# Hybrid decoder block: attention masks, the attention transpose and the weight buffers done in another way

### Which function is being tuned?

```python
h = rms_norm(x, norm1_g) * (1.0 + sc1) + sh1
proj = h @ w_in + b_in                       # 1024 -> 2304
q, k, v, gb, gc, xs = split(proj)            # 512, 128, 128, 512, 512, 512
q, k = rope(q), rope(k)
# softmax over a window of 128 keys (own block of 128 and the one before it,
# band 0 <= diff < 128) and one learned sink per head
y_attn = sliding_window_attention(q, k, v, sinks)
y_conv = gc * causal_dwconv3(gb * xs, conv_w)
y = concat([rms_norm(y_attn, g_attn), rms_norm(y_conv, g_conv)])
x = x + g1 * (y @ w_o)
h = rms_norm(x, norm2_g) * (1.0 + sc2) + sh2
gate, val = split(h @ w_up)                  # 1024 -> 2 x 2816
f = silu(causal_dwconv3(gate, fw, fb)) * val
x = x + g2 * (f @ w_down)                    # 2816 -> 1024
out = rms_norm(x, final_norm_g)
```

### What does the change do?

- The mask matmul is dropped. `maskb` holds 1 and 0, and VectorE applies it after the exponential, to both key groups at once: `min(p, 3e38) * mask` on 128x1024 bf16.
- A step `u` is now a query block and a key block (`kb`, 0 the one before, 1 the own one); it computes the scores of both key groups, one after the other, from partitions 0 to 63 and 64 to 127 into banks 5 and 6.
- Exponential in stage 0, mask in stage 1, values in stage 3 (1 before), normalization in stage 4 (2), square in stage 5 (3), scaling in stage 6 (5).
- The 4 TensorE transposes per query block and their copy by ScalarE become one DMA transpose from `ynb` to `yTa`, issued by SP. The output projection waits for it, and `ynb` is written again only after it.
- `wsi` and `wdn` have 3 buffers. `ca_rep`, used at the start alone, lies in `wdn[2]`.
- The rounds of the attention take more of the list, it starts earlier (0.62 of the FFN's rounds, 0.66 before), and a gap stands between it and the output projection.

```diff
-NWI = 2
+NWI = 3
 NWU = 3
-NWD = 2
+NWD = 3
...
     for t in range(14):
-        yield ("att", t), 1.6
+        yield ("att", t), 2.2
+    yield ("gap", 0), 5.0
     for t in range(11):
         yield ("wo", t), 2.2
...
-SPANS = [(("tab", "n1", "t1", "win"), 0.02, 0.63), (("att", "wo", "t2"), 0.66, 0.94)]
+SPANS = [(("tab", "n1", "t1", "win"), 0.02, 0.63), (("att", "gap", "wo", "t2"), 0.62, 0.95)]
...
-        ca_rep = sb("ca_rep", [128, 8, 128], BF16)
+        ca_rep = wdn[2][:].rearrange("p j n -> p (j n)")[:, 0:1024].rearrange("p (k m) -> p k m", k=8)
...
         def tensor_program(e):
...
-                        if stage == 0:
-                            q.wait_ge(dv_rope, 15 * c + 15)
+                        if stage == 0 and (c, u) != (0, 0):
+                            kb = u % 2
                             q.wait_ge(dv_v, 4 * c + 4)
-                            for ki, kb in enumerate(kbs(c, u)):
-                                bank, before = att_bank(c, ("sc", 2 * u + ki))
-                                if before is not None:
-                                    q.wait_ge(*before)
-                                ksl, kcol = kv_src(c, qb, kb)
-                                e.matmul(ps[bank][:, :], lhsT=kr[ksl][64 * g:64 * g + 64, kcol * 128:(kcol + 1) * 128],
-                                         rhs=qr[64 * g:64 * g + 64, :, qb * 128:(qb + 1) * 128], start=True, stop=False)
-                                e.matmul(ps[bank][:, :], lhsT=ident_b[:], rhs=maskb[0 if kb == "cur" else 1][:],
-                                         start=False, stop=True).then_inc(pe_sc, 1)
-                        elif stage == 1:
-                            n = len(kbs(c, u))
-                            q.wait_ge(ac_exp, exps(c, u) + n)
+                            q.wait_ge(ac_exp, exps(c, u))
+                            ksl, kcol = kv_src(c, qb, kb)
+                            for kg in range(2):
+                                e.matmul(ps[5 + kg][:, :],
+                                         lhsT=kr[ksl][64 * kg:64 * kg + 64, kcol * 128:(kcol + 1) * 128],
+                                         rhs=qr[64 * kg:64 * kg + 64, :, qb * 128:(qb + 1) * 128], start=True,
+                                         stop=True).then_inc(pe_sc, 1)
+                        elif stage == 3:
+                            q.wait_ge(dv_mk, masked(c, 2 * qb + 1))
...
-                        elif stage == 6 and g == 1:
-                            bank, before = att_bank(c, ("yt", qb))
-                            q.wait_ge(dv_yn, 4 * c + qb + 1)
-                            q.wait_ge(*before)
-                            for j in range(4):
-                                ins = e.transpose(psb[bank][:, j * 128:(j + 1) * 128], ynb[qb % 2][:, j * 128:(j + 1) * 128],
-                                                  ident_b[:])
-                            ins.then_inc(pe_yt, 1)
                 elif kind == "wo":
...
-                    q.wait_ge(ac_yev, 4 * c + 4)
+                    for s in range(2):
+                        q.wait_ge(d_yt[s], 16 * (2 * c + 2))
...
         def vector_program(e):
...
-                                scalar1=-1.0, scalar2=30000.0, op0=ALU.add, op1=ALU.mult)
+                                scalar1=1.0, scalar2=None, op0=ALU.mult)
...
-                        if stage == 2:
+                        if stage == 1 and (c, u) != (0, 0):
+                            kb = u % 2
+                            q.wait_ge(ac_exp, exps(c, u) + 2)
+                            at = qb % 2 * 4 + 2 * kb
+                            pair = px[:, at:at + 2, :]
+                            e.scalar_tensor_tensor(out=pair, in0=pair, scalar=3.0e38,
+                                                   in1=maskb[1 - kb][:].unsqueeze(1).broadcast_to([128, 2, T]),
+                                                   op0=ALU.min, op1=ALU.mult).then_inc(dv_mk, 1)
+                        elif stage == 4:
...
-                        elif stage == 5 and g == 1:
+                        elif stage == 6 and g == 1:
                             i = sK * 4 + qb
                             q.wait_ge(gp_r["at"], 4 * c + qb + 1)
-                            q.wait_ge(pe_yt, 4 * c + qb - 1)
+                            q.wait_ge(d_yt[qb % 2], 16 * (2 * c + qb // 2))
...
         def sync_program(e):
...
+                if kind == "att" and t >= 7 and t % 2 == 1:
+                    qb = (t - 7) // 2
+                    q.wait_ge(dv_yn, 4 * c + qb + 1)
+                    q.wait_ge(pe_win, 21 * c + 21)
+                    e.dma_start(out=yTa[:, :, qb * 128:(qb + 1) * 128], in_=ynb[qb % 2][:],
+                                transpose=True).then_inc(d_yt[qb % 2], 16)
```

More of the change, by code:

```diff
@@ L287, in build_nc @@
         d_pos0 = sem("d_pos0")
+        d_yt = [sem(f"d_yt{i}") for i in range(2)]
         d_pos = sem("d_pos")
@@ L301, in build_nc @@
         pe_pv = sem("pe_pv")
-        pe_yt = sem("pe_yt")
         pe_wo = sem("pe_wo")
@@ L317, in build_nc @@
         ac_exp = sem("ac_exp")
-        ac_yev = sem("ac_yev")
         ac_g = sem("ac_g")
@@ L334, in build_nc @@
         dv_ya = sem("dv_ya")
+        dv_mk = sem("dv_mk")
         dv_yn = sem("dv_yn")
@@ L376, in staged @@
                 q.wait_ge(d_su[i % NWU], 16 * (i // NWU))
-            elif kind == "dn" and i >= NWD:
+            elif kind == "dn" and i < NWD:
+                q.wait_ge(pe_ada, 24)
+            elif kind == "dn":
                 run0, b0 = divmod(i - NWD, NB)
@@ L396, in build_nc @@
                 sq_at["fn", c, t] = len(sq_at) + 1
-            elif kind == "att" and t >= 4 and t % 2 == 0 and t <= 10:
-                sq_at["at", c, t // 2 - 2] = len(sq_at) + 1
+            elif kind == "att" and t >= 6 and t % 2 == 0 and t <= 12:
+                sq_at["at", c, t // 2 - 3] = len(sq_at) + 1
         def ring_loads(n, first, ring):
@@ L405, in xs, with kbs, exps, masked @@
             return (4 * c + tt) % NX
[L407 to L413, removed]
+        def kbs(c, qb):
+            return [1] if c == 0 and qb == 0 else [0, 1]
+        def exps(c, r):
+            return max(16 * c + 2 * r - 2, 0)
+        def masked(c, r):
+            return 8 * c + r
         def kv_src(c, qb, kb):
-            if kb == "cur":
+            if kb == 1:
                 return c % 2, qb
@@ L420, in kv_src @@
             return 1 - c % 2, 3
[L422 to L447, removed]
         def win_evicted(c, a):
@@ L564, in tensor_program @@
                             po = ps[OB[g]][:, 0:260].rearrange("p (h d) -> p h d", h=4)
+                            kk = kbs(c, qb)
                             for i in range(4):
-                                for ki, kb in enumerate(kbs(c, u)):
+                                for kb in kk:
                                     vsl, vt = kv_src(c, qb, kb)
-                                    ins = e.matmul(po[:, i, :], lhsT=pT[(2 * u + ki) % 8][:, i * 128:(i + 1) * 128],
-                                                   rhs=Vaug[vsl][:, vt, g, :], start=ki == 0, stop=ki == n - 1)
+                                    ins = e.matmul(po[:, i, :], lhsT=pT[qb % 2 * 4 + 2 * kb + g][:, i * 128:(i + 1) * 128],
+                                                   rhs=Vaug[vsl][:, vt, g, :], start=kb == kk[0], stop=kb == 1)
                             ins.then_inc(pe_pv, 1)
-                        elif stage == 6 and g == 1:
-                            bank, before = att_bank(c, ("yt", qb))
-                            q.wait_ge(dv_yn, 4 * c + qb + 1)
-                            q.wait_ge(*before)
-                            for j in range(4):
-                                ins = e.transpose(psb[bank][:, j * 128:(j + 1) * 128], ynb[qb % 2][:, j * 128:(j + 1) * 128],
-                                                  ident_b[:])
-                            ins.then_inc(pe_yt, 1)
                 elif kind == "wo":
@@ L729, in scalar_program @@
                         qb, g = divmod(u, 2)
[L730 to L734, removed]
+                        if stage == 0 and (c, u) != (0, 0):
+                            for kg in range(2):
+                                q.wait_ge(pe_sc, exps(c, u) + kg + 1)
+                                q.wait_ge(pe_pv, 8 * c + 2 * qb - 2)
                                 q.wait_ge(pe_ss, c + 1)
-                                e.activation(out=pT[(2 * u + ki) % 8], in_=ps[bank][:, :], func=AF.Exp,
+                                e.activation(out=pT[qb % 2 * 4 + 2 * (u % 2) + kg], in_=ps[5 + kg][:, :], func=AF.Exp,
                                              scale=0.125).then_inc(ac_exp, 1)
-                        elif stage == 3 and g == 1:
+                        elif stage == 5 and g == 1:
                             q.wait_ge(dv_ya, 8 * c + u + 1)
                             square("at", c, qb, yat[qb % 2][:], 512)
[L741 to L746, removed]
```

(6 more changed lines are left out.)

### Where does the old version spend its time?

One profiled execution on the slowest core, in us unless ns is written; L12 is line 12 of the kernel. 1 busy time (PEld: TensorE's weight loads), 2 busy tenths in 40 slices (PEclk: granted clock), 3 DMA queues, 4 the chain that ended last, 5 costly groups with the idle time before them and its releaser, 6 DMA issues.

```text
span 3191.2 us, 48925 instructions; the slowest of 8 cores (3175.8 to 3191.2 us)
## 1 busy us (share of the span) xinstructions
PE 2900.2 (91%) x15321; PEld 1359.1 (43%) x15620; DVE 1712.3 (54%) x3595; ACT 1359.9 (43%) x2174; POOL 376.2 (12%) x788
## 2 busy tenths in 40 slices
PE   2567889999999999999999999999999999999996
PEld 1233334444444444444444444444444444444442
DVE  2634656465565646546564654656465454646453
ACT  3254434444544344454434435443443544344331
POOL 0010120201002020101102010110202011020101
PEclk9778999999999999999999999999999999999998
DMA  8967764444434444443543444344344434444334
GB/s 244 298 200 241 247 203 152 142 146 137 151 129 156 151 146 146 146 143 124 168 150 133 147 138 145 121 165 155 133 152 135 146 129 159 149 140 152 109 129 139
DMA packets 219340, 502.22 MB, mean 157 GB/s; under 512 B 16144, under 2 KB 125712, under 8 KB 215120
## 3 DMA queue, kind: packets, MB, share of 16 engines
q1 hardware_dynamic: 195120, 412.30, 39.8%
q0 software_dynamic: 23968, 86.78, 7.4%
HBM read 443.45 MB, written 55.57 MB: 156 GB/s over the span
## 4 chain that ended last, share of the span: by engine, by line
PE 78%; DMA 12%; issue 4%; ACT 3%; DVE 2%; SPq 1%; POOL 0%; DVEq 0%; ACTq 0%; another core or an unknown queue 0%; POOLq 0%
PE ps L610 17%; PE ps L621 16%; PE ps L641 15%; PE ps L521 14%; PE ps L592 7%; DMA sb_wdn<-wdn_bf 4%; DMA sb_wsu<-ws_bf 3%; PE ps L553 2%; PE ps L555 2%; PE ps L568 1%; PE ps L498 1%; DMA sb_fT<-ada_w 1%; DMA ws_bf<-sb_wsi 1%; DMA sb_wsi<-ws_bf 1%; DMA sb_fT<-w_o 1%
## 5 line engine op out<-in xcount | busy, mean ns | idle before, releaser
L610 PE MATMUL ps<-sb_hTf,sb_wsu 128*128 128x512 bf16 x2744 | 662.2, 383 | 49.6 <-DMA sb_wsu<-ws_bf 24.8
L641 PE MATMUL ps<-sb_wdn,sb_fT 128*128 128x512 bf16 x2742 | 667.8, 382 | 43.3 <-DMA sb_wdn<-wdn_bf 38.3
L621 PE MATMUL ps<-sb_hTf,sb_wsu 128*128 128x512 bf16 x2766 | 660.2, 380 | 2.9
L521 PE MATMUL ps<-sb_hTm,sb_wsi 128*128 128x512 bf16 x2123 | 504.5, 384 | 28.5 <-DMA sb_wsi<-ws_bf 14.4
L976 DVE SCALAR_TENSOR_TENSOR sb_a1b<-ps,sb_fcw,sb_a1b 128x511 f32<-128x511 f32 x352 | 263.1, 747 | 470.2 <-ACT sb_a1b L757 470.0
L610 PEld LDWEIGHTS ps<-sb_hTf,sb_wsu 128*128 128x128 bf16 x2816 | 270.1, 98 | 374.9 <-issue 78.0
L621 PEld LDWEIGHTS ps<-sb_hTf,sb_wsu 128*128 128x128 bf16 x2816 | 276.0, 98 | 333.8 <-issue 2.7
L641 PEld LDWEIGHTS ps<-sb_wdn,sb_fT 128*128 128x128 bf16 x2816 | 270.5, 98 | 338.8 <-issue 55.8
L757 ACT ACTIVATE sb_a1b<-ps,sb_fcb,sb_fcw 128x512 f32<-128x512 f32 x352 | 270.9, 769 | 242.4 <-PE ps L610 240.3
L656 ACT ACTIVATE sb_junk<-sb_xin 128x1024 bf16<-128x1024 f32 x192 | 202.1, 1053 | 385.3 <-DVE sb_xin L960 338.8
L521 PEld LDWEIGHTS ps<-sb_hTm,sb_wsi 128*128 128x128 bf16 x2176 | 214.1, 99 | 290.9 <-issue 41.7
(11 more groups left out here) (118 smaller groups left out, 2630.2 us busy)
## 6 DMA issues: line engine op xcount, KB each, us to landing
sb_wsu<-ws_bf SPq DMA_DIRECT2D x330, 512.0 KB, 3.5
sb_wdn<-wdn_bf SPq DMA_DIRECT2D x150, 512.0 KB, 3.9
sb_wsi<-ws_bf SPq DMA_DIRECT2D x135, 512.0 KB, 4.5
out<-sb_xin POOLq DMA_DIRECT2D x64, 512.0 KB, 3.8
sb_xin<-x POOLq DMA_DIRECT2D x52, 512.0 KB, 5.0
sb_xin<-w_up_l SPq DMA_DIRECT2D x22, 1024.0 KB, 8.1
sb_xin<-ada_w SPq DMA_DIRECT2D x12, 1024.0 KB, 10.4
sb_fT<-ada_w SPq DMA_DIRECT2D x12, 1024.0 KB, 11.8
```

The lines of the kernel that those rows point to most:

```text
L521: ins = e.matmul(ps[bank][:, :], lhsT=wsi[piece % NWI][:, kc, a % 2 * 128:(a % 2 + 1) * 128], rhs=hTm[:, kc, :], start=kc == 0, stop=kc == 7)
L610: ins = e.matmul(ps[t % 2][:, :], lhsT=wsu[n % NWU][:, kc, 0:128], rhs=hTf[:, kc, :], start=kc == 0, stop=kc == 7)
L621: ins = e.matmul(ps[2 + j % 2][:, :], lhsT=wsu[n % NWU][:, kc, 128:256], rhs=hTf[:, kc, :], start=kc == 0, stop=kc == 7)
L641: ins = e.matmul(ps[tt][:, :], lhsT=fT[:, j, tt * 128:(tt + 1) * 128], rhs=wdn[w % NWD][:, j - DB[b][0], :], start=j == 0, stop=j == NJ - 1)
```

### How fast was the old version?

| | |
|---|---|
| median of 3 runs | 3196.94 us (3192.48 to 3211.15) |
| the profiled execution's own time | 3192.84 us |
| its span, slowest core | 3191.2 us (cores 3175.8 to 3191.2) |
| TensorE matmuls busy | 2900.2 us, 91% |
| VectorE busy | 1712.3 us, 54% |
| ScalarE busy | 1359.9 us, 43% |
| GpSimd busy | 376.2 us, 12% |
| mean granted TensorE clock, by core | 0.971 to 0.976 of full speed |
| DMA | 502.22 MB, mean 157 GB/s |
| chain that ended last | PE 78%, DMA 12%, issue 4%, ACT 3%, DVE 2% |

### Faster or slower?

Slower: a run takes 0.71% more time than it did.

The changed kernel took 3217.69 us (median of 10 runs), the kernel before 3195.66 us in the same runs. The ratio is 1.0071, with a 95% interval of 1.0047 to 1.0095: slower by 0.7%. The ratio leaves out executions in which one die of the chip ran at a lower clock, one of each kernel here. The forecast was 3055 us, with 2990 to 3145 as the range.

What follows compares the result with a forecast made beforehand. The prediction took TensorE to bound the kernel nearly everywhere, 2900.2 of 3191.2 us busy. Its terms summed as 3197 - 145 - 26 - 30 + 55 = 3051 us; it predicted 3055 us, range 2990 to 3145.

Steps and rivals of the forecast that it cites:

- 145 us of masks and scores: Attention on TensorE: dropping the mask matmuls and pairing the 64-row score matmuls saves 108 to 177 us, say 145.
- 26 us of transposes: Attention on TensorE: removing its 256 transposes saves 26 us more.
- 30 us of waits for weights: Down projection: a third weight buffer ends most of the 43.3 us its matmuls idled, say 30.
- giving 55 us back: Output projection waiting for the last DMA transpose: 45 us over the chunks plus 10 us for the first chunk.
- Removed instructions of TensorE should therefore shorten the program almost one for one.: Whole kernel: TensorE bounds it nearly everywhere, 2900.2 of 3191.2 us busy, so work taken off it shortens the time.
- the 108 to 177 that the forecast allowed: Attention scores and masks: 163 to 204 us before, 55 us after, or 27 if pairs run together; saving 108 to 177.
- I count nothing: Masks on VectorE: 127 operations, 162 us, given no cost because VectorE has room and two rounds precede the value product.
- the two rounds that the forecast saw between mask and value product: Attention schedule: two rounds lie between VectorE's mask and the value product, a reason to count 0 us for masks.
- 3 us a chunk for the DMA transposes, and 10 us for the first.: Output projection: waits for the last DMA transpose, 3 us a chunk, 45 in all; 10 for the first, with nothing hiding it.
- The forecast's own rival, 3220 us: Slow DMA transposes delay weight loads and output projection, 15 us in each of 15 chunks: about 3220 us; slower, chance 0.11.

### Why was the prediction wrong?

The forecast was 3055 us, by taking 145 us of masks and scores, 26 us of transposes and 30 us of waits for weights off the time, and giving 55 us back. The measured time is 3218 us, 0.7% above the kernel before.

**The main cause.** The work did leave TensorE, but the attention stretch is set by a chain through four engines, and the change made this chain longer in several places. The kernel with nothing but the third buffers took 3134 us; against it the rest of the change lost 95 us. With only the third buffers changed, TensorE idles 2.1 us between the start of a chunk's attention and its output projection; in the changed kernel it idles 12.2 us, in every chunk, and part of the matmuls behind the gaps run at half the clock. Of these 12.2 us, 5.5 are waits for masked probabilities, 5.2 for exponentials and 1.2 for the DMA transposes. The 10 us more in each of 16 chunks undo the 167 us of busy time (141 of scores and masks, 26 of transposes) that left it. No single part of the change does it. In shares of the time of before, from kernels that differ in one part:

| part | change of time |
|---|---|
| third buffers | -2.25% (72 us) |
| mask matmuls dropped, in the old attention | -1.2% (37 us) |
| DMA transposes for TensorE's, in the old attention | +1.3% (42 us) |
| mask operation on VectorE, in the new attention | +0.7 to +1.0% (22 to 32 us) |
| early place of the rounds, in the new attention | +0.3 to +0.6% (11 to 20 us) |
| the rest, by difference | about +1.5% (48 us) |

Each difference is good to 9 to 16 us, and the parts were measured in different kernels, so the table is a rough account and its sum no proof; the early place is barely clear of nothing. By it the move of the masks alone was worth 0.2 to 0.5%, and the move of the transposes lost 1.3%. The rest, the largest loss in the table, holds both groups' scores in the one pair of banks, the later stages, and the later projection. These were not taken apart, and which of them costs what stays open. That the exponentials are a link of the chain is shown by taking half of each away, which gave 36 us.

**"Removed instructions of TensorE should therefore shorten the program almost one for one."** This step failed. It rested on TensorE being busy 81.43 of 88.00 us in a stretch around one chunk's attention. That share is an average over unlike parts: 31.49 of 35.40 us from the attention's start to the output projection, and 38.84 of 39.70 behind that. And in the first part being busy is not being the limit: the scores, the exponentials and the value product wait for each other. With the mask matmuls taken out of the old attention, and nothing put in their place, 37 us came of the 80 to 130 us they occupied. With as many zero matmuls put back into the new one, 81 of 122 us came back: there TensorE's work counts for more, because it sits between one pair of exponentials and the next.

**The size of the work removed: right by busy time.** Scores and masks fell from 204 to 63 us of TensorE's busy time, 141 against the 145 forecast, and the transposes' 26 us went. The two 64-row score matmuls of a pair do run side by side: 0.39 us for both at the full clock. By steps in the chain of waits it is less: 508 steps of 0.32 us (163 us) became 127 pairs of 0.39 (50 us), 113 us, near the low end of the 108 to 177 that the forecast allowed.

**"A third buffer ... say 30."** Right in mechanism, too small: the buffers alone took the kernel to 3134 us, 72 us. The forecast counted the waits of the down matmuls; it left out the start, where casts and stores share the same buffers (about 19 us there), and the waits for the input weights (14.4 us).

**"I count nothing" for VectorE's mask.** This step failed too. VectorE's load was right (154.9 us forecast as 162), and by its load it has room. But the two rounds that the forecast saw between mask and value product are one: the value product of a query block needs the mask of the block's second step, which is made in the round just before. And VectorE works in order, and the mask waits behind the scaling of an earlier block, which waits for GpSimd's root. Without the operation the kernel's ratio to the one before was 1.0001, against 1.0071 with it. The timeline of VectorE in the changed kernel (start, us, line; the wait ahead of it in brackets):

```profile
1701.18 0.48 DVE L923 TENSOR_SCALAR sb_ynb<-sb_yat,sb_ry_at 128x512 bf16<-128x512 f32 x1 [2.25 <-POOL sb_ry_at L1024]
...
1702.65 1.22 DVE L899 SCALAR_TENSOR_TENSOR sb_px<-sb_px,sb_maskb 128x1024 bf16<-128x1024 bf16 x1
...
1704.81 1.22 DVE L899 SCALAR_TENSOR_TENSOR sb_px<-sb_px,sb_maskb 128x1024 bf16<-128x1024 bf16 x1
```

The value product on TensorE had waited 2.25 us for the second of these:

```profile
1706.28 0.60 PE L546 MATMUL ps<-sb_Vaug,sb_px 128*128 128x65 bf16 x8 [2.25 <-DVE sb_px L899]
```

**3 us a chunk for the DMA transposes, and 10 us for the first.** The changed kernel waits 30 us for them in all, 1.2 to 2 us a chunk, only because its projection was moved back and its attention forward. At the old places, in the old attention, they cost 42 us net of what TensorE saves. The chain of waits at the end of one attention of the changed kernel (start, us, what) has no matmul of TensorE for 19 us (its down matmuls ran meanwhile, off the chain), and the transpose is 3.1 us of them; the squares of the final norm and of the attention on ScalarE (L627), the roots on GpSimd and the scaling on VectorE come one after the other:

```profile
1890.38 0.42 PE ps L531 x2
...
1892.76 0.21 ACT sb_junk L627
...
1893.12 0.41 POOL sb_ss_fn L1012
...
1894.54 0.10 issue
1894.64 1.40 POOL sb_ry_at L1020
1896.17 0.20 POOL sb_ry_at L1024
1896.60 0.34 issue
1896.94 0.17 DVE sb_den L908
1897.27 0.19 DVE sb_rec L912
1897.55 0.44 DVE sb_yat L915
...
1898.66 0.20 ACT sb_junk L627
...
1899.00 1.24 POOL sb_ss_at L1012
...
1905.66 0.50 DVE sb_ynb L923
1906.19 0.34 issue
1906.54 3.12 DMA sb_hTm<-sb_ynb
1909.66 0.14 issue
1909.79 2.49 PE ps L563 x8
```

**The forecast's own rival, 3220 us, is right by luck.** It had each slow DMA transpose hold up the weight loads and the projection for 15 us a chunk. The changed kernel waits 1.2 to 2 us a chunk for the transposes, 2.2 us in all for down weights (38.3 before) and 22.7 for up weights (24.8 before). The sum came out near the measured 3218 us, the mechanism did not.

**What was not seen at all: the early place.** The diff sets the attention's first five rounds ahead of the first down round, where one stood before, into a stretch with no other work for TensorE, and it sets the last SiLU between two exponentials. The forecast read this line of the diff and put no term for it. On the old attention the new places alone (gap and later projection among them) made 3326 us, 3.7% over the kernel before; table loads for the exponential went from 16 to 31 and for the SiLU from 1 to 16. In the changed kernel there are 31 and 16 such loads, and with its attention back in its place 16 and 1; yet on the new attention the early place costs only 0.3 to 0.6%, since the longer chain, started late, is waited for at its other end: with the attention back in its place the waits for exponentials and masks halved, and the wait for the transposes rose from 1.2 to 3.9 us a chunk.

**The clock.** The windows of one attention of the changed kernel (us, busy of PE, PEld, DVE, ACT, POOL, granted clock, DMA share, GB/s) show it fall behind the first waits:

```profile
1679.80:1685.00 5.20, 1.33 (x22) 0.67 (x19) 1.49 (x4) 3.45 (x5) 2.02 (x2) 1.00 0.54 185
1685.00:1692.00 7.00, 2.50 (x22) 1.29 (x22) 4.03 (x7) 5.37 (x8) 0.00 (x0) 0.55 0.00 0
```

TensorE was busy 1.33 of 5.20 us, and then the granted clock was 0.55, so mostly the lower of its two levels, 1.2 GHz; eight down matmuls right after took 3.53 us in the chain of waits and not 1.73. The mean over the run fell from 0.971 to 0.976 down to 0.944 to 0.949. It adds to the loss: against the kernel with the third buffers alone (0.975 to 0.979) the value matmuls took 63.2 us and not 54.2, the down matmuls some 12 us more, and the 127 score pairs 63.1 us and not the 50 of 0.39 us each. That is some 35 us, an estimate from these rows, and part of it may fall into waits. That the gaps bring the low clock is what the order in time suggests and is not shown; idle time alone does not set it, for with the attention back in its place and no masks TensorE idled nearly as long in this stretch (11.6 us a chunk and not 12.2), at a mean clock of 0.960 to 0.965.

### What carries over to other kernels?

Before taking work off the busiest engine, ask of each stretch whether it is bound by that engine or by a loop in which its work is only one link; a share of 90% tells nothing of that, and a mean over two stretches less. Where a diff shifts rounds in a schedule, write out the new order and look what other work stands between two dependent rounds, and which functions of ScalarE now alternate. Here the two offloads each set one more link into the chain; the link cost 0.7 to 1.0% for the masks and 1.3%, net, for the transposes. The one part that shortened no work at all, a third buffer for two of the weights, gave 2.25%.

### What did the runs show of the hardware?

- Two matmuls on partitions 0 to 63 and 64 to 127, one after the other into different banks, took 0.39 us together, as long as one alone in the chain of waits: the busy time of 254 fell from 102.2 to 63.1 us. The Trainium skill ("TensorE: Matmul & The Clock Gate", section "The mechanism" of Part 3) says that matmuls of different row groups of the array overlap. The trace agrees.
- Alternating 64-row and 128-row matmuls of 512 columns took 0.32 us a step in the kernel before, where eight down matmuls in a row took 1.73 us, 0.22 each. By an estimate from these two the switch costs 0.1 us. The Trainium skill ("TensorEngine Tiling (Array Packing)", "Key Properties") says that changing the tiling mode drains the engine. The steps agree.
- A DMA transpose of 128x512 bf16 (128 KB) within SBUF took 3.6 us from issue to landing (median of 64 in the changed kernel), as long as an up-weight load of 512 KB (3.6 us), and the 64 of them brought 34,814 packets more, 544 each. The output stores took 6.3 us to land in the changed kernel and 3.8 before, but not because of the transposes alone: with them in the old attention it was 3.9 us (4.4 with the third buffers and no transposes), and in the changed kernel with the attention late 4.8.
- `scalar_tensor_tensor` on 128x1024 took 1220 ns with bf16 operands (the masks, 127 times) and 1277 ns with fp32 ones (the final norm, 64 times).
